# A two-layer decoder step: the input projection's last two units moved into heads 1 and 2 of the prompt attention

**Profiler page.** One profiled execution on the slowest core, in us unless ns is written; L12 is line 12 of the kernel. 1 busy time (PEld: TensorE's weight loads), 2 busy tenths in 40 slices (PEclk: granted clock), 3 DMA queues, 4 the chain that ended last, 5 costly groups with the idle time before them and its releaser, 6 DMA issues.

```text
span 887.5 us, 16944 instructions
## 1 busy us (share of the span) xinstructions
PE 820.3 (92%) x6158; PEld 743.1 (84%) x6158; DVE 608.6 (69%) x924; ACT 425.3 (48%) x714; POOL 259.6 (29%) x230
## 2 busy tenths in 40 slices
PE   6899994996949999999999999989979999999997
PEld 4878793661529999999999999967679999999996
DVE  4688977563065888888556655759875988887553
ACT  5544322432134755555445433567455655555443
POOL 3286955732102322222001000171313322222010
PEclk9999995566679999999999999999989999999997
DMA  9947577852844565554556655515627655544531
GB/s 297 304 143 261 190 267 273 289 192 74 264 143 143 163 206 172 175 174 130 172 189 195 185 172 173 158 57 158 191 72 231 196 189 188 179 144 137 178 127 50
DMA packets 154966, 159.83 MB, mean 180 GB/s; under 512 B 10817, under 2 KB 136397, under 8 KB 154895
## 3 DMA queue, kind: packets, MB, share of 16 engines
q1 hardware_dynamic: 146752, 154.22, 54.1%
q10 hardware_dynamic: 7294, 3.21, 1.3%
q0 software_dynamic: 864, 1.68, 0.7%
HBM read 150.76 MB, written 8.50 MB: 179 GB/s over the span
## 4 chain that ended last, share of the span: by engine, by line
PE 75%; DVE 9%; ACT 4%; SPq 4%; DMA 3%; issue 3%; POOL 1%; ACTq 0%; DVEq 0%
PE bank L1577 21%; PE bank L1578 21%; PE bank L1579 21%; DVE w_lo L1069 2%; PE bank L1792 2%; DMA w_raw<-in_ab_w_in 1%; DMA kv<-in_cache_k 1%; DVE sc_all L1124 1%; SPq L352 1%; ACT w_hi L637 1%; PE bank L1751 1%; SPq L332 1%; PE bank L1924 1%; SPq L346 1%; PE bank L1971 1%
## 5 line engine op out<-in xcount | busy, mean ns | idle before, releaser
L1069 DVE TENSOR_TENSOR w_lo<-w_raw,w_hi 128x1024 fp32r<-128x1024 f32 (+2 forms) x230 | 294.9, 1285 | 90.2 <-ACT w_hi L637 89.9
L637 ACT ACTIVATE w_hi<-w_raw 128x1024 fp32r<-128x1024 f32 (+2 forms) x230 | 227.5, 992 | 245.8 <-PE bank L1579 237.0
L1577 PE MATMUL bank<-actB_hi,w_hi 128*128 128x264 f32 x704 | 200.4, 285 | 1.4 <-DVE actB_lo L1075 1.4
L1578 PE MATMUL bank<-actB_lo,w_hi 128*128 128x264 f32 x704 | 199.5, 283 | 0.0
L1579 PE MATMUL bank<-actB_hi,w_lo 128*128 128x264 f32 x704 | 199.3, 283 | 0.0
L1577 PE MATMUL bank<-actA_hi,w_hi 128*128 128x264 f32 x624 | 184.1, 295 | 3.9 <-DVE z L1527 1.6
L1578 PE MATMUL bank<-actA_lo,w_hi 128*128 128x264 f32 x624 | 179.5, 288 | 0.0
L1579 PE MATMUL bank<-actA_hi,w_lo 128*128 128x264 f32 x624 | 179.1, 287 | 0.0
L1577 PEld LDWEIGHTS bank<-actB_hi,w_hi 128*128 128x128 f32 x704 | 132.6, 188 | 1.8 <-DVE actB_lo L1075 1.6
L1578 PEld LDWEIGHTS bank<-actB_lo,w_hi 128*128 128x128 f32 x704 | 132.7, 188 | 0.1
L1579 PEld LDWEIGHTS bank<-actB_hi,w_lo 128*128 128x128 f32 x704 | 132.0, 187 | 0.0
(11 more groups left out here) (353 smaller groups left out, 1115.9 us busy)
## 6 DMA issues: line engine op xcount, KB each, us to landing
w_raw<-in_ffn_w SPq DMA_DIRECT2D x44, 1024.0 KB, 5.2
kv<-in_cache_k SPq DMA_DIRECT2D x64, 256.0 KB, 3.8
w_raw<-in_c_w_in SPq DMA_DIRECT2D x16, 1024.0 KB, 5.6
w_raw<-in_ab_w_in SPq DMA_DIRECT2D x13, 1024.0 KB, 6.7
w_raw<-in_ffn_w SPq DMA_DIRECT2D x16, 768.0 KB, 4.4
w_raw<-in_ffn_w SPq DMA_DIRECT2D x16, 640.0 KB, 4.1
w_raw<-in_cache_v SPq DMA_DIRECT2D x24, 256.0 KB, 4.4
v_far<-in_cache_v SPq DMA_DIRECT2D x16, 256.0 KB, 5.2
```

The lines of the kernel that those rows point to most:

```text
L637: A(whi[u % RING][:, 0:nk, :], raw[pair_of(u) % RING][:, 0:nk, first_col(u):first_col(u) + P], ACT.Copy).then_inc(sem("hi_ready"), 1)
L1069: V.tensor_tensor(wlo[u % RING][:, 0:nk, :], raw[pair_of(u) % RING][:, 0:nk, first_col(u):first_col(u) + P], whi[u % RING][:, 0:nk, :].bit ...
L1577: M(bank[b][:, 0:T], hi[:, k, :], src[0][:, k0 + k, :], start=first and k == 0, stop=False)
L1578: M(bank[b][:, 0:T], hi[:, k, :], src[1][:, k0 + k, :], start=False, stop=False)
```

**Old kernel.**

| | before |
|---|---|
| median of 3 runs | 889.95 us (889.26 to 891.47) |
| profiled execution: its time, span | 889.16 us, 887.5 us |
| PE, DVE, ACT, POOL busy | 92%, 69%, 48%, 29% |
| mean granted TensorE clock | 0.933 |
| PE busy from 110 to 270 us | 124.5 of 160 us |

**Reference program.**

```python
z = rmsnorm(x, norm_g) @ w_in
qa, ka, va, qb, kb, vb, gb = jnp.split(z, AB_SPLITS, axis=-1)     # 512 columns each
...
oa = moba_attend(qa, pos, k_all, v_all)                           # 8 heads x 64
ob, s_new = retention(qb, kb, vb.reshape(B, T, H_B, DV_B), s0, chunk)
ob = head_rmsnorm(ob, ret_g) * jax.nn.silu(gb.astype(F32)).reshape(B, T, H_B, DV_B)
mix = jnp.concatenate([oa.reshape(B, T, W_A), ob.reshape(B, T, W_B).astype(x.dtype)], axis=-1)
return mix @ w_out, ka, va, s_new
```

**Modification.** Units 26 and 27 leave the projection's loop. TensorE multiplies them in iterations 1 and 2 of the loop over heads, behind the scores of heads 3 and 4, in banks 0 and 1, which the value products use next. VectorE evicts them at the end of its own heads 1 and 2. Some waits of SyncE's value loads on finished units are written anew: of the pairs 8 to 15 those from 9 to 13 now wait for 26, 27, 28, 28 and 28 finished units, where they waited for 25, 26, 26, 27 and 27.

```diff
+U_LATE = 26
...
+        def in0_bank(u):
+            return (u - U_LATE) % 2 if u >= U_LATE else u % RING
...
                 elif i < 16:
-                    v_pair(3 + (i - 8) // 4, i % 4, ("mm_done", 25 + (i - 8) // 2))
+                    v_pair(3 + (i - 8) // 4, i % 4, ("mm_done", min(17 + i, 28)))
...
+            def evac_straight(u):
+                dve.wait_ge(sem("mm_done"), u + 1)
+                V.tensor_tensor(z0[:, u, :], bank[in0_bank(u)][:, 0:T], rstd[:], ALU.mult).then_inc(sem("evac_done"), 1)
...
-                if u in STRAIGHT:
-                    dve.wait_ge(sem("mm_done"), u + 1)
-                    V.tensor_tensor(z0[:, u, :], bank[u % RING][:, 0:T], rstd[:], ALU.mult).then_inc(sem("evac_done"), 1)
+                if u in STRAIGHT and u < U_LATE:
+                    evac_straight(u)
...
                 if h >= 1:
                     k_sum(17 + 2 * h)
+                if h in (1, 2):
+                    evac_straight(U_LATE + h - 1)
...
-            for u in range(28):
-                claim(u % RING, evacuated(u)[0].name, evacuated(u)[1])
-                unit(u, u % RING, actA, ready=("norm_lo", 0) if u == 0 else None)
+            def in0_unit(u):
+                claim(in0_bank(u), evacuated(u)[0].name, evacuated(u)[1])
+                unit(u, in0_bank(u), actA, ready=("norm_lo", 0) if u == 0 else None)
+
+            for u in range(U_LATE):
+                in0_unit(u)
...
                 if h + 2 < H:
                     attn_s(h + 2)
+                if h < 3:
+                    in0_unit(U_LATE + h - 1)
                 if h >= 2:
                     attn_pv(h - 2)
```

**Outcome.** The kernel now needs 0.9% more time.

The changed kernel takes 899.75 us against 891.24 us (medians of 20 runs each); the ratio is 1.009, 95% interval 1.0066 to 1.0113. It is slower by about 8 us. The profiled execution took 896.55 us, with a span of 894.9 us and a mean granted clock of 0.934.

The account below looks back on a forecast made before the run. The prediction took a chain of key pages (SyncE issues, GpSimd multiplies, VectorE sums), not TensorE's work, to bound the kernel. Plus 9, minus 2.5, minus about 1.5 gave about plus 5 us: 895.0 us, range 886.5 to 902.5.

Parts of the forecast that it names:

- A second cost: In the heads: VectorE must evict unit 26 before head 2's softmax, delaying head 2, whose transposes precede unit 27; no separate price.
- The step that said that the projection's saving would not reach the heads: Ahead of head 0: about 5.8 us less TensorE time, but softmax follows a key sum; heads begin at most about 0.5 us earlier.
- The step that gave the units' places: Inside the heads: unit 26 runs from about 146 to 151 us, unit 27 ends at about 158 to 162.
- The sum: Whole kernel: plus 9, minus 2.5, minus about 1.5, together about plus 5 us.
- the hold: SyncE's queue: twelfth value pair waits for unit 27, later key pages stand behind it, 8 to 12 us late; plus 9.
- The relief by an emptier DMA: From that value pair to the last key sum: an emptier DMA gives back 2 to 3 us, summed as minus 2.5.
- The clock: Drain after the last key sum: dense units raising the clock shrink it by up to 5 us; counted as minus about 1.5.
- The strongest way to the other side: In the heads: two dense units lift the clock early, it holds, no head waits for TensorE; 885 us; faster given 0.19.

**Why the prediction was right, and which term was off.**

**The main cause.** SyncE issues value pages and key pages in one program order. One value pair must wait for unit 27, whose weights it overwrites. With unit 27 in head 2 that pair goes at 159.82 us instead of 150.26, and every later key page stands behind it. The DMA engines move nothing from 155 to 160 us (share 0.00), the last head's softmax starts 9.30 us later (190.22 instead of 180.92), and the first product behind the heads comes 6.8 us later. With such a wait alone added to the kernel before, and no unit moved, the last head started 10.6 us later (2.6 us taken off, by which that execution was late ahead of the wait) and the time rose by 1.37% (interval 0.47 to 2.27%). With the waiting value pairs put behind the key pages, 5.69 of the 9.30 us went away, and the time stood 0.5% above the kernel before instead of 0.9%. With only one unit moved, so that the pair went at 151.39, nothing was lost (ratio 0.9981, interval 0.9937 to 1.0025).

**A second cost** was in the prediction as a link of the first and is one by itself: each eviction stood in VectorE's order ahead of the next head's softmax and waited 6.85 and 6.38 us for its unit. Beyond that link they added nothing in the changed kernel: the last head was 9.30 us late behind a hold of 9.56. With the queue free their delay shows: the last head was still 3.61 us late and the time 0.5% longer (interval 0.16 to 0.86%). With both evictions put one head later besides, the head was 0.26 us late and nothing was left in the time (ratio 0.9997, interval 0.9957 to 1.0038). The two intervals overlap, so how the 0.9% divides between the queue and the evictions is not settled; the prediction put a price on the queue alone.

**The step that said that the projection's saving would not reach the heads** was right. Two units less let TensorE finish its projection work 5.5 us earlier (127.09 us instead of 132.62; about 5.8 was forecast), but head 0's softmax still waited for a key page, whose product began at 130.28 (130.11 before), and started at 133.79 instead of 134.13: 0.34 us won, where at most 0.5 was said. The time went into the hole ahead of the first transposes, 12.31 us instead of 9.89. The units stood behind it, as forecast.

**The step that gave the units' places** was right. Unit 26 was forecast from 146 to 151 and ran from 144.0 to 148.95; unit 27 was to end between 158 and 162 and ended at 159.65. They began 2 us earlier since a step of VectorE's own-score work ahead of them took 0.21 us where it had taken 2.20. That was chance: in the kernel before it began inside one of GpSimd's key products (138.64 to 140.98) and ended with it, in the changed kernel it began just ahead of one.

**The sum** was plus 5 us, and the measured difference is about 8 us, 7.4 us between the profiled executions. Its terms against the traces: the hold was put at plus 9, measured 9.56. The relief by an emptier DMA was put at minus 2.5, measured 0.26: this is the term that was off. The last key sum stood 33.42 us behind the value pair before and 33.16 after. The reason is in the rows: from the pair to the next key page is 3.65 us in both kernels (150.26 to 153.91, 159.82 to 163.47), and to key page 28 18.99 and 18.93. SyncE paces that stretch with its own issues and with the register loads for the page numbers, and the DMA was no emptier once it was released: its share was 1.00 from 170 to 180 us, and 0.95 from 160 to 170 before. The clock was put at minus 1.5, measured 2.5: from the last key sum's end to the product behind the heads are 7.0 us after and 9.5 before. The traces' sum is 9.56 less 0.26 less 2.5, that is 6.8 us.

The clock term came out near its size, but not by its mechanism, and that was luck. The moved units' own rise of the clock was over by 165 us. The drain was shorter because the clock rose again about 5 us ahead of the product (0.64 from 195 to 196 us, 1.00 behind), where before it rose about 2 us ahead of it (0.97 from 192 to 193). No run ties that to the moved units.

**The strongest way to the other side**, a clock raised early by the dense units that holds through the heads, did not come. The units did raise it, to 1.00 by 148 us and again by 159, and it was back at 0.50 by 152 and by 165.

The Trainium skill (Trainium Kernel Development and Optimization, section Key Constraints) says that DMAs of all issuing queues run on the same 16 engines, and that issuing from several only saves the sequencer's issue time. No run here shows this: none issued the value pages from another engine. The trace shows that the DMA engines had room, with a share of 0.00 from 155 to 160 us, and that what was lost was SyncE's time, waiting.

**What to carry to other kernels.**

Before a unit of work is moved to a later place, look up who waits for its end, loads that reuse its buffers above all, and what stands behind that wait in the same issuing program: one blocked load holds every later one, however free the DMA is. Put loads with late waits behind those that the critical chain needs. Look, too, where the moved work's result is taken up: an eviction put ahead of the chain's next step makes that step wait for the unit. Work taken off the front of a stage gains only what the stage's first consumer can use, here 0.34 us of 5.5, and work put behind a hole does not fill it.

**What the runs showed of the hardware.**

TensorE's clock moved more often than expected. In the changed kernel it stood at 0.50 when unit 26 began, rose during it (1.00 from 148 to 149 us, after TensorE had been busy since 141.65), fell after an idle time from 149.8 us on, and rose again inside unit 27. In the kernel before the heads' own products kept TensorE busy for 6.00 of 6.00 us from 158 to 164, by modelled ends, and the clock stayed at 0.50; yet products of the same kind ended the heads at 1.00, from 192 us on in the kernel before and from 196 in the changed one. What raises it is not settled here. Busy time by stretch in the changed kernel; of the last three numbers the first is PEclk:

```profile
148.00:149.00 1.00, 1.00 (x9) 0.86 (x9) 0.01 (x1) 0.00 (x0) 0.45 (x1) 1.00 1.02 389
...
152.00:153.00 1.00, 0.33 (x2) 0.33 (x3) 1.00 (x2) 1.00 (x3) 1.00 (x1) 0.50 0.91 326
...
158.00:159.00 1.00, 1.00 (x10) 1.00 (x9) 0.00 (x0) 0.00 (x0) 0.00 (x0) 0.91 0.00 0
...
195.00:196.00 1.00, 1.00 (x6) 0.70 (x5) 0.00 (x0) 0.47 (x2) 0.00 (x0) 0.64 0.98 377
```

So the time of the first product behind the heads carries chance from the clock: the way to it from the last head's softmax took between 10.0 and 15.4 us in the seven kernels profiled. To compare orders of issue, that softmax is the better mark.

A small VectorE step, the last of the own scores (8x64 elements), took 0.21 us in four of the seven profiled executions, where it began between two of GpSimd's key products. In the three where it began during one it ended 0.07 or 0.08 us after that product and took 1.54 to 2.20 us.
